# Sums of squares of query and key in a delta-rule layer: one full-precision product replaced by two rounded ones

## The chip, the cores and the metric

The kernel runs on one core of a Trainium2 chip. The metric is the device time of one launch in microseconds. The kernel before took 2027.15 us in the median of three runs (2026.24 to 2029.54).

## The reference, cut to what matters

The program is a stack of two blocks over 512 tokens of width 1024, batch 1, all in float32. The first block has four layers: a gated convolution, an attention with forgetting gates, a gated delta rule ("gdn" in the code), a window attention. The second block has three branches and a feed-forward part. The change touches the third layer alone. There, queries and keys of 8 heads of width 128 are normalised by the root of their sum of squares, before a recurrence in chunks:

```
qkv = jax.nn.silu(causal_conv(qkv, w_conv))
q, k, v = jnp.split(qkv, 3, axis=-1)
q = q * lax.rsqrt(jnp.sum(q * q, axis=-1, keepdims=True) + EPS) * (1.0 / math.sqrt(d))
k = k * lax.rsqrt(jnp.sum(k * k, axis=-1, keepdims=True) + EPS)
o = chunk_gated_delta(q, k, v, g, beta)
```

## The kernel before, in words

Activations lie with the feature on the partition and the 512 tokens along the free dimension. Every large projection is cut into tiles of 128 output features. One tile is eight steps over the input features, and one step is three products of 128x128 by 128x512, since weights and activations are held as a rounded high part and a low part: high x high, high x low, low x high (lines 1934 to 1936, `project`). Weights arrive in pieces of 512 KB (SyncE's queue); GpSimd rounds a piece into `w_hi` (line 412) as soon as TensorE has finished the piece three before it, and VectorE subtracts it from the original into `w_lo` (line 430, through the helper `tt`).

In the third layer each round r of 0 to 8 projects head r (four tiles: query, key, value, gate; steps 0 to 31) and, from r = 1 on, runs the recurrence of head r-1 beside it. No planner decides the order: each engine has its own program, and calls of `fill` in it say after which piece of the recurrence how many steps of the projection (TensorE) or pieces of the work on its tiles (ScalarE, VectorE) follow. Round 0, called the opening below, has no recurrence beside it; VectorE computes the layer's gates there as well (a running sum over the tokens among them). Round 8 has no projection of this layer.

The work on a tile, `gdn_tile`, has one function on each of three engines. On VectorE: evacuate the tile from PSUM with a scaling (`evac`), three taps of a convolution, the halves of `w_lo` (`weight_halves`), and `scaled`, which multiplies query or key by the inverse root. On ScalarE: the first tap, then `Silu`, then for query (part 0) and key (part 1) `Square` into `sq[:, 1, :]`; in the next part's turn the inverse root (`root`, a logarithm and an exponential) of the sum in `ps_aux`. On TensorE: the sum over the 128 partitions is a product of a matrix of ones with `sq[:, 1, :]` in full float32 (through `mm_last`, which cuts the 512 columns into 384 and 128; the profile shows four matmuls for it). It stands in the order of the steps: after step 15 for the query and after step 23 for the key, and in the opening after steps 18 and 25 (`FIRST_SQUARES`). Between step 15 and step 16 of a steady round stand the 64 small products of level 2 of the inversion of the head's triangular matrix; they read the copy of the level before, which ScalarE makes (line 1362, `spare<-ps_att`) right after its square. After step 24 follow the products of level 6.

Each engine takes its instructions in the order written; a wait on a semaphore holds everything behind it on that engine.

Of the kernel before, what the change touches and what calls it, by code (L numbers as in the profile page):

```python
# [15 lines left out]
P = 128  # L16
# [144 lines left out]
def block_program(nc, a, out):  # L161
# [3 lines left out]
    with ExitStack() as ctx:  # L165
# [5 lines left out]
        def s(name):  # L171
            if name not in sems:
                sems[name] = ctx.enter_context(nc.semaphore(name))
            return sems[name]
# [49 lines left out]
        def mat(name):  # L224
            return mats[:, MAT[name], :]
# [76 lines left out]
        sq2 = A(3, T)  # L302
        rstd_final, mix_w = sb("rstd_final", [P, T]), sb("mix_w", [P, ND])
        swa["sin"] = rstd_final[:]
        gate_norm = {"fox_w_f": cols[:, ND:2 * ND], "gdn_w_gates": cols[:, 2 * ND:3 * ND], "ml_w_gates": mix_w[:]}

        def gate_tiles(w, c):
# [47 lines left out]
        LAST_PIECE.update({LAST_FILL + at: (3 + i // BANKS, i % BANKS) for i, at in enumerate((1, 2, 4, 5, 7, 8, 9, 11, 14))})  # L355
        LAST_PIECE[LAST_FILL + 20] = (0, BANKS)
        FOURTH = tile_of("gdn_w_out", BANKS)
        FIRST_SQUARES = {2 * ND + 2: 1, 3 * ND + 1: 2}
        WARM = 22
        JOINED = 4  # L360
        FIRST_SQ = (0, 1, 2, 0, 1, 2, 0, 2)
# [35 lines left out]
        @block.gpsimd  # L397
        def _(pool):
            pool.memset(v_tmp[:, 0:P], 1.0 / D).then_inc(s("mean_set"), 1)
            for n, (w, i, k0, kc, c, _, _, _, _, t) in enumerate(UNITS):  # L400
                if w in GATES:
                    continue
                pool.wait_ge(s(f"w_raw{n % RAW}"), 16 * (n // RAW + 1))
                if ASIDE.get(n) == "fox_w_out":
                    pool.wait_ge(s("sm_scores"), NT * (FOX_H - 1))
                elif ASIDE.get(n) == "gdn_w_out":
                    pool.wait_ge(s("gdn_T"), 5 * (GDN_H - 2) + 4)
                elif ASIDE.get(n) == "swa_w_out":
                    pool.wait_ge(s("sm_scores"), SCORES["swa"] + 4 * (ND - 2))
                elif n >= SPLIT:  # L410
                    pool.wait_ge(s("unit_done"), n - SPLIT + 1)
                pool.tensor_scalar(w_whole(n, kc * c)[0], w_raw(n, kc * c), 1.0, 0.0, mult, add).then_inc(s("w_rounded"), 1)  # L412
# [3 lines left out]
        def _(dve):  # L416
# [12 lines left out]
            def tt(o, p, q, op):  # L429
                return dve.tensor_tensor(o, p, q, op)  # L430
# [42 lines left out]
            def evac(t, dst, n=P, tokens=T, scale=None, ahead=True):  # L473

                ps, freed = take(t, ahead)
                tt(dst, ps[0:n, 0:tokens], (rstd if scale is None else scale)[0:n, 0:tokens], mult).then_inc(s(freed), 1)
                dve.wait_ge(s(freed), reads(t))
# [213 lines left out]
            def gdn_tile(r, part):  # L691

                t = tile_of("gdn_w_in", part * 8 + r)
                dst = F["qkvz"[part]][:, r % 2, :]
                if part == 3:
                    evac(t, dst, ahead=False)
                    yield
                    yield from weight_halves(t)
                    return
                n, j = 3 * r + part, part * 8 + r  # L700
                if n:
                    dve.wait_ge(s("gdn_conv"), n)
                evac(t, F["u"][:, 3:3 + T], ahead=False)

                def scaled():

                    dst = F["qkv"[part - 1]][:, r % 2, :]
                    dve.wait_ge(s("gdn_rn"), 2 * r + part)
                    stt(dst, dst, GDN_SCALE if part == 1 else 1.0, F["n"], mult, mult).then_inc(s("gdn_qk"), 1)

                if part == 2 and r == 0:
                    scaled()
                yield
                if n and r == 0:
                    dve.wait_ge(s("gdn_silu"), n)
                if r == 0:
                    step(ts(F["t"], F["u"][:, 3:3 + T], col("gdn_w_conv", 3 * 24 + j), mult))
                for k in range(3):
                    yield
                    if k == 0 and r:  # L720
                        dve.wait_ge(s("gdn_tap"), n - 2)
                    if k == 1 and r == 0 and part == 2:
                        yield from weight_halves(t)
                    tap = stt(F["t"], F["u"][:, k:k + T], col("gdn_w_conv", k * 24 + j), F["t"], mult, add)
                    if k < 2:
                        step(tap)
                    else:
                        tap.then_inc(s("gdn_conv"), 1)
                yield
                yield from weight_halves(t)  # L730
                if part == 1 or part and r:
                    scaled()
# [31 lines left out]
            def chunks(ap):  # L764

                return ap.rearrange("p (c t) -> p c t", c=NT)
# [24 lines left out]
            def gdn_head(h, fill, more):  # L791
# [8 lines left out]
                    gdn_gate(h - 1)  # L800
                dve.wait_ge(s("gdn_tok"), 2 * h + 1)
                step(tt(chunks(F["kbg"]), chunks(ps_att[:, 1, :]), column(1, h), mult))
                tt(chunks(F["kd"]), chunks(ps_att[:, 1, :]), column(2, h), mult).then_inc(s("gdn_kd"), 1)
                dve.wait_ge(s("gdn_tok"), 2 * h + 2)
                tt(chunks(F["vb"]), chunks(ps_att[:, 2, :]), column(0, h), mult).then_inc(s("gdn_vb"), 1)
                dve.wait_ge(s("gdn_vb"), h + 1)
                if 0 < h < GDN_H - 1:
                    gdn_gate(h - 1)
                if h == GDN_H - 1:
# [535 lines left out]
        def _(act):  # L1345
# [159 lines left out]
            def gdn_tile(r, part):  # L1505
                dst = F["qkvz"[part]][:, r % 2, :]
                if part == 3:
                    return

                def tap():  # L1510

                    t, n, j = tile_of("gdn_w_in", part * 8 + r), 3 * r + part, part * 8 + r
                    act.wait_ge(bank_read(t), reads(t))
                    activation(F["t"], F["u"][:, 3:3 + T], ACT.Copy, scale=col("gdn_w_conv", 3 * 24 + j)).then_inc(s("gdn_tap"), 1)

                if r and part < 2:
                    tap()
                yield
                if part:
                    use(ACT.Exp)  # L1520
                    act.wait_ge(s("gdn_ss"), 2 * r + part)
                    if 2 * r + part > 1:
                        act.wait_ge(s("gdn_qk"), 2 * r + part - 1)
                    root(F["n"], ps_aux[:], "gdn_rn")
                for i in range(4):
                    yield
                    if i == 0 and r and part == 2:
                        tap()
                use(ACT.Silu)
                act.wait_ge(s("gdn_conv"), 3 * r + part + 1)  # L1530
                activation(dst, F["t"], ACT.Silu).then_inc(s("gdn_silu"), 1)
                if part < 2:
                    act.wait_ge(s("gdn_silu"), 3 * r + part + 1)
                    if 2 * r + part:
                        act.wait_ge(s("gdn_ss"), 2 * r + part)
                    activation(sq[:, 1, :], dst, ACT.Square).then_inc(s("gdn_sq"), 1)

            for part in range(2):
                for _ in gdn_tile(0, part):
# [349 lines left out]
        def _(pe):  # L1889
# [216 lines left out]

            def gdn_tile(r, part):
                if part in (1, 2):
                    pe.wait_ge(s("gdn_sq"), 2 * r + part)
                    pe.wait_ge(*aux("gdn_rn", 2 * r + part))  # L2110
                    mm_last(ps_aux[:], mat("ones"), sq[:, 1, :]).then_inc(s("gdn_ss"), 1)

            def four(o, l, r, start=True, stop=True):

# [4 lines left out]
            def gdn_head(h, fill):  # L2119
# [22 lines left out]
                pe.wait_ge(s("gdn_osq"), h)  # L2142
                pe.wait_ge(s("gdn_o"), h)
                four(X, lambda c: blk(k_, c), B("kb")).then_inc(s("gdn_A"), 1)
                pe.wait_ge(s("gdn_kd"), h + 1)
                four(Y, lambda c: blk(k_, c), lambda c: blk(q_, c)).then_inc(s("gdn_A"), 1)
                fill(GDN_FILL["U0"])
                pe.wait_ge(s("gdn_vb"), h + 1)
                fill(1)
                for l in range(1, 7):  # L2150
                    d = 1 << l
# [61 lines left out]
            for r in range(GDN_H + 1):  # L2213
                done = [0]

                def fill(n, r=r, done=done):
                    for _ in range(n):
                        if r < GDN_H and done[0] < 4 * ND:
                            project(1)
                            if r and done[0] % ND == ND - 1:  # L2220
                                gdn_tile(r, done[0] // ND)
                            if r == 0 and done[0] in FIRST_SQUARES:
                                gdn_tile(r, FIRST_SQUARES[done[0]])
                        if r == GDN_H and done[0] in LAST_PIECE:
                            three_one(*LAST_PIECE[done[0]])
                        done[0] += 1
                if r:
                    gdn_head(r - 1, fill)
                else:
                    fill(2)  # L2230
                    sum_squares(2)
                    fill(4 * ND - 2)
                fill(max(0, 4 * ND - done[0]))
# [326 lines left out]
```

## Time and profile before

| | |
|---|---|
| median of the runs | 2027.15 us |
| span of the profiled execution, first to last instruction | 2026.0 us |
| TensorE busy | 2000.9 us, 99% |
| VectorE busy | 1455.5 us, 72% |
| ScalarE busy | 584.3 us, 29% |
| GpSimd busy | 353.2 us, 17% |
| chain that ended last | TensorE 85%, VectorE 9%, ScalarE 4% |

The span is the profiled execution's own time as the profile has it; it lies 1.15 us below the median of the runs. A matmul's duration in the profile holds its drain, which overlaps the next one: two starts tell more than a duration. PE is TensorE, DVE VectorE, ACT ScalarE, POOL GpSimd, SP SyncE. `L1983` and `L430` are lines of helpers that many places call, so a row is told apart by its operands and its time.

### The profile page before, as it was taken

Reading aid. Unit: us, or ns where it says so; the run is one execution under the profiler, and the core shown is the slowest. Engines: PE = TensorE matmul, PEld = TensorE weight load, DVE = VectorE, ACT = ScalarE, POOL = GpSimd, SP = SyncE. Lnnn points to the kernel's source line nnn. Section 1 sums busy time; section 2 is a strip of 40 time slices with the busy share of each in tenths; the row PEclk is TensorE's granted clock in tenths of the full one; section 3 lists DMA queues with packets and bytes.
Section 4 is the critical chain, followed back from the end, with each engine's and each line's share of the span. In section 5 each row is a group of like instructions: output and inputs, shape, how many; then the busy total and the mean of one; then the engine's idle time right before and its main releaser. Section 6 shows DMA issues by size and latency. Waiting matters only on the chain.

```text
span 2026.0 us, 31822 instructions
## 1 busy us (share of the span) xinstructions
PE 2000.9 (99%) x12918; PEld 1608.2 (79%) x12918; DVE 1455.5 (72%) x2281; ACT 584.3 (29%) x1013; POOL 353.2 (17%) x317
## 2 busy tenths in 40 slices
PE   9999999999999999999999999999999999999999
PEld 7888888887777777777888877777888888888887
DVE  6666666667867777678997877576566769849973
ACT  2000122222655454434873233533210010000000
POOL 2121111111110110011112212111112212222221
PEclk9999999999999999999999999999999999999999
DMA  5323322222211121122222323111223323322232
GB/s 184 102 90 99 100 84 78 94 84 75 85 64 54 64 70 58 65 84 84 63 73 84 126 78 99 42 63 48 78 83 94 107 91 104 104 94 94 94 99 89
DMA packets 53361, 173.52 MB, mean 86 GB/s; under 512 B 6464, under 2 KB 6720, under 8 KB 53088
## 3 DMA queue, kind: packets, MB, share of 16 engines
q1 hardware_dynamic: 48112, 161.46, 24.2%
q10 hardware_dynamic: 5104, 10.03, 1.9%
q8 instruction: 103, 1.69, 0.3%
q14 instruction: 42, 0.34, 0.1%
HBM read 169.30 MB, written 2.16 MB: 85 GB/s over the span
## 4 chain that ended last, share of the span: by engine, by line
PE 85%; DVE 9%; ACT 4%; issue 2%; DMA 1%; ACTq 0%; DVEq 0%; SPq 0%
PE ps_lin L1934 24%; PE ps_lin L1936 23%; PE ps_lin L1935 23%; PE ps_att L1983 7%; PE ps_aux L1983 4%; DVE arena L436 3%; ACT arena L1362 2%; DVE arena L430 2%; PE ps_att L1992 1%; DVE w_lo L430 1%; ACT L1368 1%; DVE arena L433 1%; PE ps_lin L1954 1%; PE ps_lin L1956 0%; PE ps_lin L1955 0%
## 5 line engine op out<-in xcount | busy, mean ns | idle before, releaser
L1934 PE MATMUL ps_lin<-xw_hi,w_hi 128*128 128x512 f32 x1704 | 689.9, 405 | 1.2 <-issue 0.6
L1936 PE MATMUL ps_lin<-xw_hi,w_lo 128*128 128x512 f32 x1704 | 665.6, 391 | 0.0
L1935 PE MATMUL ps_lin<-xw_lo,w_hi 128*128 128x512 f32 x1704 | 664.8, 390 | 0.0
L412 POOL TENSOR_SCALAR w_hi<-raw 128x1024 fp32r<-128x1024 f32 (+2 forms) x309 | 348.8, 1129 | 1655.3 <-PE ps_lin L1936 1537.3
L1362 ACT ACTIVATE arena<-arena 128x512 f32<-128x512 f32 (+7 forms) x331 | 206.4, 630 | 750.2 <-DVE arena L430 361.4
L430 DVE TENSOR_TENSOR w_lo<-raw,w_hi 128x1024 fp32r<-128x1024 f32 (+2 forms) x340 | 376.6, 1110 | 45.5 <-POOL w_hi L412 16.9
L1934 PEld LDWEIGHTS ps_lin<-xw_hi,w_hi 128*128 128x128 f32 x1704 | 320.6, 188 | 68.5 <-issue 4.3
L1936 PEld LDWEIGHTS ps_lin<-xw_hi,w_lo 128*128 128x128 f32 x1704 | 320.1, 188 | 68.6
L1935 PEld LDWEIGHTS ps_lin<-xw_lo,w_hi 128*128 128x128 f32 x1704 | 320.9, 188 | 59.3 <-issue 0.5
L430 DVE TENSOR_TENSOR arena<-ps_lin,rstd 128x512 f32<-128x512 f32 (+3 forms) x220 | 147.6, 671 | 182.4 <-PE ps_lin L1936 173.9
L1934 PE MATMUL ps_lin<-y_hi,w_hi 128*128 128x512 f32 (+1 forms) x544 | 205.2, 377 | 0.0
L1935 PE MATMUL ps_lin<-y_lo,w_hi 128*128 128x512 f32 (+1 forms) x544 | 205.0, 377 | 0.0
L1936 PE MATMUL ps_lin<-y_hi,w_lo 128*128 128x512 f32 (+1 forms) x544 | 204.9, 377 | 0.0
L436 DVE SCALAR_TENSOR_TENSOR arena<-arena,cols 128x512 f32<-128x512 f32 x206 | 155.5, 755 | 20.8 <-ACT arena L1362 13.9
L1983 PEld LDWEIGHTS ps_att<-arena 32*32 32x32 f32 (+3 forms) x1872 | 108.0, 138 | 45.5 <-issue 27.4
L1983 PE MATMUL ps_att<-arena 32*32 32x32 f32 (+8 forms) x1872 | 139.8, 249 | 2.0 <-DVE arena L430 0.9
L1934 PEld LDWEIGHTS ps_lin<-y_hi,w_hi 128*128 128x128 f32 x544 | 102.4, 188 | 18.9
L1935 PEld LDWEIGHTS ps_lin<-y_lo,w_hi 128*128 128x128 f32 x544 | 102.4, 188 | 18.8
L1936 PEld LDWEIGHTS ps_lin<-y_hi,w_lo 128*128 128x128 f32 x544 | 102.4, 188 | 18.8
L430 DVE TENSOR_TENSOR x<-x,ps_lin 128x512 f32<-128x512 f32 x63 | 43.2, 686 | 93.0 <-PE ps_lin L1936 87.7
L430 DVE TENSOR_TENSOR arena<-arena 128x512 f32<-128x512 f32 (+5 forms) x136 | 93.4, 694 | 11.9 <-ACT arena L1362 7.9
L1368 ACT ACT_TABLE_LOAD x71 | 91.1, 1283 | 3.8 <-PEq L2554 1.7
(188 smaller groups left out, 1697.2 us busy)
## 6 DMA issues: line engine op xcount, KB each, us to landing
raw<-in_w_up SPq DMA_DIRECT2D x44, 512.0 KB, 3.3
raw<-in_conv_w_in SPq DMA_DIRECT2D x32, 512.0 KB, 3.3
raw<-in_fox_w_in SPq DMA_DIRECT2D x32, 512.0 KB, 3.3
raw<-in_gdn_w_in SPq DMA_DIRECT2D x32, 512.0 KB, 3.3
raw<-in_w_gate SPq DMA_DIRECT2D x24, 512.0 KB, 3.3
raw<-in_swa_w_in SPq DMA_DIRECT2D x20, 512.0 KB, 3.3
raw<-in_w_ml SPq DMA_DIRECT2D x16, 512.0 KB, 4.0
raw<-in_w_down SPq DMA_DIRECT2D x16, 512.0 KB, 3.5
```

The costliest lines, as they stand in the source:

```text
L412: pool.tensor_scalar(w_whole(n, kc * c)[0], w_raw(n, kc * c), 1.0, 0.0, mult, add).then_inc(s("w_rounded"), 1)
L430: return dve.tensor_tensor(o, p, q, op)
L433: return dve.tensor_scalar(o, p, a1, a2, op0, op1) if op1 else dve.tensor_scalar(o, p, a1, None, op0)
L436: return dve.scalar_tensor_tensor(o, p, sc, q, op0, op1)
L1362: return act.activation(o, i, func, **k)
L1368: act.preload_act_table_set(loaded[0])
L1934: pe.matmul(o, wh, hi, start=first and k == 0, stop=False)
L1935: pe.matmul(o, wh, lo, start=False, stop=False)
L1936: ins = pe.matmul(o, wl, hi, start=False, stop=last and k == kc - 1)
L1954: pe.matmul(o, wh, y_hi[:, k, :], start=k == 0, stop=False)
L1983: return pe.matmul(o, l, r, start=start, stop=stop)
L1992: return pe.transpose(o, i, mat("ident")[0:n, 0:n])
```

## The change

ScalarE squares query (or key) twice: once in float32 into `sq[:, 1, :]` as before, and once rounded into `head_sq[0]`, which is the last row of `y_hi`, free at that time. VectorE subtracts the rounded square from the exact one into `head_sq[1]` (last row of `y_lo`), directly behind its evacuation of the next tile. TensorE multiplies both parts, one after the other, by a matrix of ones in the rounded type, `sum_w`, which GpSimd sets at the start of the program. The sum is moved back by one step: after steps 16 and 24, in the opening after 19 and 26. Apart from that one counter (`gdn_kd`) is merged into another (`gdn_vb`), with the same places of release.

```diff
+        sum_w = sb("sum_w", [P, P], f32r)
+        head_sq = y_hi[:, GDN_H - 1, :], y_lo[:, GDN_H - 1, :]
...
-        FIRST_SQUARES = {2 * ND + 2: 1, 3 * ND + 1: 2}
+        FIRST_SQUARES = {2 * ND + 3: 1, 3 * ND + 2: 2}
...
             pool.memset(v_tmp[:, 0:P], 1.0 / D).then_inc(s("mean_set"), 1)
+            pool.memset(sum_w[:].bitcast(f32), 1.0).then_inc(s("mean_set"), 1)
...
                 evac(t, F["u"][:, 3:3 + T], ahead=False)
+                if part:
+                    dve.wait_ge(s("gdn_sq"), 2 * r + part)
+                    tt(head_sq[1], sq[:, 1, :], head_sq[0].bitcast(f32), sub).then_inc(s("gdn_sq_low"), 1)
...
-                tt(chunks(F["kd"]), chunks(ps_att[:, 1, :]), column(2, h), mult).then_inc(s("gdn_kd"), 1)
+                tt(chunks(F["kd"]), chunks(ps_att[:, 1, :]), column(2, h), mult).then_inc(s("gdn_vb"), 1)
...
-                dve.wait_ge(s("gdn_vb"), h + 1)
+                dve.wait_ge(s("gdn_vb"), 2 * h + 2)
...
-                    activation(sq[:, 1, :], dst, ACT.Square).then_inc(s("gdn_sq"), 1)
+                    activation(sq[:, 1, :], dst, ACT.Square)
+                    activation(head_sq[0], dst, ACT.Square).then_inc(s("gdn_sq"), 1)
...
-                    pe.wait_ge(s("gdn_sq"), 2 * r + part)
+                    pe.wait_ge(s("mean_set"), 2)
+                    pe.wait_ge(s("gdn_sq_low"), 2 * r + part)
                     pe.wait_ge(*aux("gdn_rn", 2 * r + part))
-                    mm_last(ps_aux[:], mat("ones"), sq[:, 1, :]).then_inc(s("gdn_ss"), 1)
+                    mm(ps_aux[:], sum_w[:], head_sq[0], True, False)
+                    mm(ps_aux[:], sum_w[:], head_sq[1], False, True).then_inc(s("gdn_ss"), 1)
...
-                            if r and done[0] % ND == ND - 1:
-                                gdn_tile(r, done[0] // ND)
+                            if r and done[0] and done[0] % ND == 0:
+                                gdn_tile(r, done[0] // ND - 1)
```

## Rows read from the trace of the kernel before

**Rows 1.** Stretches (length; busy us of PE, PEld, DVE, ACT, POOL; clock): opening, one steady head.

```profile
514.00:536.00 22.00, 21.46 (x108) 16.95 (x107) 21.13 (x33) 15.19 (x21) 3.46 (x3) 1.00 0.22 71
577.00:620.00 43.00, 42.59 (x625) 32.86 (x623) 31.47 (x61) 22.08 (x33) 4.18 (x5) 1.00 0.19 63
```

**Rows 2.** Order of time (start, duration, engine, operation), opening, both sums.

```profile
519.23 0.64 ACT L1362 ACTIVATE sq<-arena 128x512 f32<-128x512 f32 x1
519.30 0.49 DVE L433 TENSOR_SCALAR arena<-arena,cols 128x512 f32<-128x512 f32 x1
...
525.68 1.03 PE L1983 MATMUL ps_aux<-sq,mats 128*128 128x384 f32 x4
...
526.75 0.60 ACT L1362 ACTIVATE arena<-ps_aux 128x512 f32<-128x512 f32 x1 [0.40 <-PE ps_aux L1983]
...
527.34 0.69 DVE L430 TENSOR_TENSOR arena<-ps_lin,rstd 128x512 f32<-128x512 f32 x1
527.38 0.63 ACT L1362 ACTIVATE arena<-arena 128x512 f32<-128x512 f32 x1
...
528.12 0.69 DVE L436 SCALAR_TENSOR_TENSOR arena<-arena 128x512 f32<-128x512 f32 x1
...
531.38 0.50 PE L1934 MATMUL ps_lin<-xw_hi,w_hi 128*128 128x512 f32 x1 [0.54 <-DVE w_lo L430]
```

**Rows 3.** Order of time around the first sum of a steady head.

```profile
591.43 0.63 ACT L1362 ACTIVATE sq<-arena 128x512 f32<-128x512 f32 x1
...
591.97 0.27 ACT L1362 ACTIVATE spare<-ps_att 128x128 f32<-128x128 f32 x1
...
592.29 0.39 PE L1936 MATMUL ps_lin<-xw_hi,w_lo 128*128 128x512 f32 x1
592.52 1.03 PE L1983 MATMUL ps_aux<-sq,mats 128*128 128x384 f32 x4
592.81 0.68 DVE L430 TENSOR_TENSOR arena<-ps_lin,rstd 128x512 f32<-128x512 f32 x1
592.84 1.05 POOL L412 TENSOR_SCALAR w_hi<-raw 128x1024 fp32r<-128x1024 f32 x1 [8.31 <-PE ps_lin L1936]
...
593.48 0.75 PE L1983 MATMUL ps_att<-spare 32*32 32x32 f32 x64
...
594.16 0.50 PE L1934 MATMUL ps_lin<-xw_hi,w_hi 128*128 128x512 f32 x1
...
595.74 0.46 PE L1983 MATMUL ps_att<-arena 32*32 32x32 f32 x32
```

**Rows 4.** Order of time around the second sum of the same head.

```profile
604.53 0.39 PE L1936 MATMUL ps_lin<-xw_hi,w_lo 128*128 128x512 f32 x1
604.77 1.03 PE L1983 MATMUL ps_aux<-sq,mats 128*128 128x384 f32 x4
605.07 0.69 DVE L430 TENSOR_TENSOR arena<-ps_lin,rstd 128x512 f32<-128x512 f32 x1 [1.16 <-PE ps_lin L1936]
605.09 1.04 POOL L412 TENSOR_SCALAR w_hi<-raw 128x1024 fp32r<-128x1024 f32 x1 [11.20 <-PE ps_lin L1936]
...
605.55 0.47 PE L1934 MATMUL ps_lin<-xw_hi,w_hi 128*128 128x512 f32 x1
...
606.41 0.68 PE L1983 MATMUL ps_att<-arena 64*64 64x64 f32 x8
```

**Rows 5.** VectorE's instructions on `w_lo`, rounds 1 to 7 (ns: least, median, most).

```profile
L430 DVE TENSOR_TENSOR w_lo<-raw,w_hi x56: 677/691/915, 535.6 to 836.8; 128x512 fp32r<-128x512 f32 x56
```

**Rows 6.** Order of time where a subtraction meets GpSimd's rounding.

```profile
706.55 1.04 POOL L412 TENSOR_SCALAR w_hi<-raw 128x1024 fp32r<-128x1024 f32 x1 [12.85 <-PE ps_lin L1936]
707.22 0.91 DVE L430 TENSOR_TENSOR w_lo<-raw,w_hi 128x512 fp32r<-128x512 f32 x1
```

**Rows 7.** Order of time, the longest wait of TensorE, in a later layer.

```profile
1184.71 1.57 PE L1983 MATMUL ps_aux<-sq,mats 128*128 128x384 f32 x4 [2.90 <-ACT sq L1362]
```

**Rows 8.** The stretch behind it (0.72: granted clock).

```profile
1184.00:1190.00 6.00, 5.29 (x17) 4.07 (x17) 3.93 (x6) 2.43 (x4) 0.00 (x0) 0.72 0.51 131
```

More of the change, by code:

```diff
@@ L2144, in gdn_head @@
                 four(X, lambda c: blk(k_, c), B("kb")).then_inc(s("gdn_A"), 1)
-                pe.wait_ge(s("gdn_kd"), h + 1)
+                pe.wait_ge(s("gdn_vb"), 2 * h + 1)
                 four(Y, lambda c: blk(k_, c), lambda c: blk(q_, c)).then_inc(s("gdn_A"), 1)
                 fill(GDN_FILL["U0"])
-                pe.wait_ge(s("gdn_vb"), h + 1)
+                pe.wait_ge(s("gdn_vb"), 2 * h + 2)
                 fill(1)
```

## The prediction

> **What bounds the kernel now.** I read the table of stretches first. In a stretch of the recurrence that covers one head, TensorE is busy 42.59 of 43.00 us, VectorE 31.47, ScalarE 22.08 [rows 1]. So TensorE's queue sets the end, and every wait put into it is lost unless a later wait shrinks by as much. The first stretch differs: while head 0's projections run and there is no recurrence beside them, VectorE is busy 21.13 of 22.00 us and TensorE 21.46 [rows 1]. There both are full, and work that VectorE gains also arrives late at TensorE: one wait of 0.54 us for the low half of a weight shows it already [rows 2]. I then read the order of time around both sums of squares of one steady head (head 1's recurrence beside head 2's projections; the pattern stands seven times) and around both of the opening.
>
> **What is removed and what it gives.** Today's sum of squares occupies TensorE's queue from 604.77 to 605.55, 0.78 us; the step behind it takes 0.86 to the next small product at 606.41 where three rounded products of 0.23 (592.29 to 592.52) and a change of kind of some 0.09 would take 0.78 [rows 3, 4]. So it costs 0.86. Two rounded products in line with projection products cost 2 x 0.23 = 0.46. If nothing waited, each sum would give back 0.40 us, sixteen of them 6.4 us.
>
> **What is added: a longer chain ahead of the sum.** Today the sum needs ScalarE's square only. Afterwards it needs, one after the other: two squares on ScalarE, VectorE's evacuation of the tile that has just been finished (the subtraction stands behind it in VectorE's queue), and the subtraction. The sum has moved back by one projection step only, and a step is 3 x 0.23 = 0.69 us. Everything behind it in TensorE's queue waits too: the projection of the next tile and head h-1's products.
>
> *Second sum of a steady head* (after step 24). The tile's last product starts at 604.53, its evacuation at 605.07 and takes 0.69, to 605.76 [rows 4]. The subtraction reads two SBUF operands, like the subtraction of the weights: 0.691 us in the median of 56, 0.915 at most [rows 5]. The long one is explained by the timeline: GpSimd's rounding runs 706.55 to 707.59, the subtraction beside it starts at 707.22, takes 0.91 and ends 0.54 after GpSimd does [rows 6]. At the place of the new subtraction GpSimd runs too, 605.09 to 606.13 [rows 4], since the same finished tile releases it. So the subtraction ends at 606.13 + 0.54 = 606.67. A hand-over takes about 0.1 (ScalarE's end at 528.01, VectorE's start at 528.12) [rows 2]: TensorE starts at 606.77, where step 24 would leave it free at about 605.46. The pair from a standstill takes 0.46 + 0.1 = 0.56 (estimate), the next small product follows at 606.77 + 0.56 + 0.09 = 607.42 against 606.41 [rows 4]: 1.01 later, the saving counted. Undelayed, the subtraction would end at 605.79 + 0.69 = 606.48 and the loss be 0.82. I take 1.01, because the rows show this very case [rows 6].
>
> The Trainium skill (SBUF — State Buffer, section "SBUF: two separate sides") says that VectorE and GpSimd share a pair of SBUF ports which whoever starts first holds for its whole instruction, VectorE needing it when both its inputs lie in SBUF. By that rule the total below is 2039.9, without it 2036.6. The trace agrees, with the 0.91 us.
>
> *First sum of a steady head* (after step 16). Here 64 small products stand between step 15 and step 16, which is why it loses less. But ScalarE's second square pushes the copy behind it, which those products need: square at 591.43, copy at 591.97 [rows 3], so the spacing is 0.54; the copy moves to 592.51, ends at 592.78 (0.27), and TensorE starts at 592.88 instead of right after 592.52. The small products take 0.68 (593.48 to 594.16), the step half of the 1.58 between 594.16 and 595.74 [rows 3]: free at 594.35. The evacuation ends at 593.49, GpSimd at 593.89 [rows 3], the subtraction 0.54 after it at 594.43, TensorE at 594.53; plus 0.56, 0.69 and 0.09 makes 595.87 against 595.74: 0.13 later. Without GpSimd's hold the subtraction is there by 594.31, nothing waits, and 0.15 is gained.
>
> Seven heads: 7 x (1.01 + 0.13) = 8.0 us; lower bound 7 x (0.82 - 0.15) = 4.7.
>
> *Opening* (head 0). First sum: the square starts at 519.23, the second 0.54 later and ends at 520.41; subtraction 520.51 to 521.20. VectorE's next operation moves from 519.30 to 521.23, 1.93 later [rows 2]; all of it queues up, as VectorE has no idle time here. TensorE loses only about 0.3, being a step further by then. Second sum: the evacuation moves from 527.34 to 529.27 and ends at 529.96, the subtraction ends at 530.68, TensorE starts at 530.78; it has been free since about 526.6 (today's sum starts at 525.68 [rows 2], plus 0.26, plus a step), a stall of 4.1 us. Its second product ends near 531.50 and ScalarE's root starts at 531.54 instead of 526.75: 4.79 later. VectorE's scaling of the key (528.12 today, right behind the root's end) waits for that root, and the weight's low half on which TensorE waits at 531.38 [rows 2] is behind it in VectorE's queue. So the opening gets 4.8 us longer. Lower bound 1.93 + 0.72 = 2.65, VectorE's added work alone, were the root's delay covered; upper 5.8, if GpSimd also holds up that weight's low half (0.5) and the clock takes some 0.5.
>
> **At nothing.** ScalarE's sixteen extra squares besides the copy above: it is idle half of a steady stretch [rows 1]; without that cover 0.54 each. The memset of the ones stands on GpSimd ahead of its wait for the first weight; uncovered it costs at most a 128x512 pass, 0.69 [rows 4]. The exchange of one counter for another releases TensorE at the same instructions as before. TensorE's added wait for the ones is fulfilled from the start.
>
> **Sum.** 4.8 + 8.0 = 12.8 us. The profiled span is 2026.0 us, 1.15 below the median of the runs, which I keep as a constant: 2027.15 + 12.8 = 2039.9. Bounds 2027.15 + 2.65 + 4.7 = 2034.5 and 2027.15 + 5.8 + 9.5 (1.35 a head) = 2042.5.
>
> **Rivals.**
> - *The products alone count* (the other side): the subtraction is there before TensorE wants it, and 16 x 0.40 = 6.4 us are gained: 2020.7. It decides from the point where the subtraction ends before step 24 does, 605.4; for it speaks VectorE's free quarter in a steady stretch [rows 1], against it that the evacuation in front can't start before 605.07 and the two take 1.38 together. 0.08.
> - *Waits swallow each other*: the losses of the steady heads are made good by the recurrence's later waits, which VectorE then meets earlier, and the opening's 4.8 is partly so: no change, 2027 to 2031. TensorE has only 0.41 us idle in a steady stretch [rows 1] to give back. 0.05.
> - *The opening is covered*: only the heads lose, and about 0.3 for the first sum: 2027.15 + 8.3 = 2035.4. For it: TensorE's own queue is long there. Against: the wait of 0.54 shows VectorE already last. 0.15.
> - *The clock falls in the opening's stall.* Rows show one such case: TensorE idle for 2.90 us before 1184.71, and behind it a granted clock of 0.72 over 6 us [rows 7, 8], which is 3.4 us at the lower level of 1.2 GHz (0.28 x 6 / 0.5), worth 1.7. The stall of 4.1 is longer. The five steps behind it (3.4 us) would be slowed, most of it inside the following wait for the weight; if none is covered, 2039.9 + 1.7 = 2041.6. 0.10.
>
> The Trainium skill (TensorE: Matmul & The Clock Gate, "Part 1: The HAM clock gate") says that the low clock is the default and that only activity lifts it. By that rule the last rival is the outcome to expect for any long stall; the trace agrees with its one case.
>
> **How the numbers follow.** The forecast, 2039.9, has 0.62 and a range of its own from 2035.5 to 2042.5. Extended to the covered opening and the lower bounds, 2032.0 to 2043.0 leaves out the first two rivals and a little above. A measurement of this kernel tells 0.2%, 4 us, from no change: slower than 2031.2 is 0.62 + 0.15 + 0.10 = 0.87, within it 0.05, faster 0.08.
>
> **What would show it.** In the changed profile: idle time of TensorE ahead of the products of the ones, released by VectorE's subtraction, about 1.3 us in each of seven heads for the second sum and 0.1 to 0.2 for the first, and about 4 us once in the opening; subtractions of 0.9 us where GpSimd is at work; small products of level 2 about 0.3 us late behind ScalarE's copy; the two products 0.23 apart. Wrong it would be if TensorE showed no idle time there, or if these waits are there and the span is not longer.

## The result, and the profile after

The changed kernel takes 2038.66 us in the median of four runs (2036.23 to 2041.13) against 2026.7 for the kernel before: 1.0057 times as long, 95% interval 1.0044 to 1.007. The forecast was 2039.9. The profiled execution took 2040.88 us, its span 2039.0 against 2026.0: 13.0 us more, where the sum said 12.8. In every run with both numbers the time is 1.74 to 1.92 us above the span, so the forecast's constant of 1.15 was some 0.7 short: the profiled execution before was one of about 2027.8 us, not the median.

The four runs lie in two pairs, 2036.23 and 2036.43 with a mean granted clock of 0.999, and 2040.88 and 2041.13 with 0.997. The profile is of the second pair, and the median lies between the pairs, where no run is. So two accounts are needed: what the change costs without the lower clock, and what the clock adds.

The stretches that answer to [rows 1], opening and one steady head (length; busy us of PE, PEld, DVE, ACT, POOL; clock):

```profile
514.00:536.00 22.00, 16.67 (x70) 12.53 (x68) 17.98 (x29) 13.26 (x20) 3.44 (x3) 1.00 0.08 26
630.00:674.10 44.10, 42.41 (x620) 32.11 (x620) 33.16 (x63) 23.00 (x35) 4.19 (x4) 1.00 0.19 61
```

TensorE, full in the opening before, now does 16.67 of 22.00 us. VectorE is busy 3 us less there too, although its work grew: it waits for ScalarE, 1.23 us for the second square and 2.13 for the root (rows below). The steady head is 1.10 us longer.

**Opening**, the order of time that answers to [rows 2]:

```profile
520.40 0.69 DVE L433 TENSOR_TENSOR y_lo<-sq,y_hi 128x512 fp32r<-128x512 f32 x1 [1.23 <-ACT y_hi L1368]
...
521.20 0.47 PE L1990 MATMUL ps_aux<-y_hi,sum_w 128*128 128x512 f32 x1 [0.45 <-issue]
...
529.11 0.69 DVE L433 TENSOR_TENSOR arena<-ps_lin,rstd 128x512 f32<-128x512 f32 x1
529.84 0.69 DVE L433 TENSOR_TENSOR y_lo<-sq,y_hi 128x512 fp32r<-128x512 f32 x1
530.63 0.47 PE L1990 MATMUL ps_aux<-y_hi,sum_w 128*128 128x512 f32 x1 [3.15 <-issue]
...
531.37 0.60 ACT L1368 ACTIVATE arena<-ps_aux 128x512 f32<-128x512 f32 x1 [3.74 <-PE ps_aux L1990]
...
532.66 0.69 DVE L439 SCALAR_TENSOR_TENSOR arena<-arena 128x512 f32<-128x512 f32 x1 [2.13 <-ACT arena L1368]
...
534.58 2.13 DVE L433 TENSOR_TENSOR w_lo<-raw,w_hi 128x512 fp32r<-128x512 f32 x2
534.91 1.26 POOL L415 TENSOR_SCALAR w_hi<-raw 128x1024 fp32r<-128x1024 f32 x1 [8.93 <-PE ps_lin L1943]
...
536.76 0.50 PE L1941 MATMUL ps_lin<-xw_hi,w_hi 128*128 128x512 f32 x1 [2.01 <-DVE w_lo L433]
```

The subtraction ends at 530.53 and the product that needs it starts 0.10 later. The profile puts the 3.15 us to "issue", that is, to nothing that it sees; the rows show whom it waited for. Root, scaling and weight follow at 531.37, 532.66 and 536.76: 4.62, 4.54 and 5.38 us later than in [rows 2].

**First and second sum of one head** (head 2's recurrence beside head 3's projections), which answer to [rows 3] and [rows 4]:

```profile
645.42 0.26 ACT L1368 ACTIVATE spare<-ps_att 128x128 f32<-128x128 f32 x1
...
645.77 1.05 POOL L415 TENSOR_SCALAR w_hi<-raw 128x1024 fp32r<-128x1024 f32 x1 [8.31 <-PE ps_lin L1943]
...
646.45 0.90 DVE L433 TENSOR_TENSOR y_lo<-sq,y_hi 128x512 fp32r<-128x512 f32 x1
...
647.45 0.47 PE L1990 MATMUL ps_aux<-y_hi,sum_w 128*128 128x512 f32 x1
...
648.79 0.45 PE L1990 MATMUL ps_att<-arena 32*32 32x32 f32 x32
...
658.12 0.69 DVE L433 TENSOR_TENSOR arena<-ps_lin,rstd 128x512 f32<-128x512 f32 x1 [1.16 <-PE ps_lin L1943]
658.15 1.04 POOL L415 TENSOR_SCALAR w_hi<-raw 128x1024 fp32r<-128x1024 f32 x1 [11.33 <-PE ps_lin L1943]
...
658.85 0.88 DVE L433 TENSOR_TENSOR y_lo<-sq,y_hi 128x512 fp32r<-128x512 f32 x1
...
659.83 0.47 PE L1990 MATMUL ps_aux<-y_hi,sum_w 128*128 128x512 f32 x1 [1.15 <-issue]
...
660.46 0.68 PE L1990 MATMUL ps_att<-arena 64*64 64x64 f32 x8
```

Both subtractions are long, 0.90 and 0.88 us, and both end 0.53 to 0.54 us behind GpSimd's rounding (646.82 and 659.19). All sixteen (ns: least, median, most):

```profile
L433 DVE TENSOR_TENSOR y_lo<-sq,y_hi x16: 691/889/1174, 520.4 to 835.4; 128x512 fp32r<-128x512 f32 x16
```

And from the view of waits in the third layer, what TensorE waited ahead of products into `ps_aux` (us in total, times, longest):

```profile
PE ps_aux L1990 <- issue: 11.9, 9, 3.2
```

The nine waits are 0.45 and 3.15 in the opening, 1.45 in one head and 1.15 in six. The first sum of a head has none in this list, but 0.45 us lie between the starts of 647.00 (the product ahead of it) and 647.45, where 0.23 is the usual spacing.

**Lengths by head.** VectorE transposes once per head at the same place in the program, so two starts give a head's length. Before, first and last of the eight:

```profile
543.53 0.45 DVE L822 STREAM_TRANSPOSE arena<-spare 128x256 f32<-128x256 f32 x1
...
846.91 0.45 DVE L822 STREAM_TRANSPOSE arena<-spare 128x256 f32<-128x256 f32 x1
```

After, the first four and the last:

```profile
548.73 0.45 DVE L828 STREAM_TRANSPOSE arena<-spare 128x256 f32<-128x256 f32 x1
...
592.38 0.45 DVE L828 STREAM_TRANSPOSE arena<-spare 128x256 f32<-128x256 f32 x1
...
639.33 0.45 DVE L828 STREAM_TRANSPOSE arena<-spare 128x256 f32<-128x256 f32 x1
...
683.45 0.45 DVE L828 STREAM_TRANSPOSE arena<-spare 128x256 f32<-128x256 f32 x1
...
860.31 0.45 DVE L828 STREAM_TRANSPOSE arena<-spare 128x256 f32<-128x256 f32 x1
```

The opening is 548.73 - 543.53 = 5.20 us longer. The seven heads took 303.38 us and take 311.58: 8.20 more. Together 13.4 of the 13.0; the rest of the program is 0.4 shorter. One head stands out: 639.33 - 592.38 = 46.95, where those behind it take 44.1, the last 44.6, and the one ahead of it 43.65. In it lie a wait of 1.45 us and, right behind, a stretch at the lower clock:

```profile
611.16 0.69 DVE L433 TENSOR_TENSOR arena<-ps_lin,rstd 128x512 f32<-128x512 f32 x1 [1.16 <-PE ps_lin L1943]
...
611.48 1.04 POOL L415 TENSOR_SCALAR w_hi<-raw 128x1024 fp32r<-128x1024 f32 x1 [11.62 <-PE ps_lin L1943]
...
611.89 1.17 DVE L433 TENSOR_TENSOR y_lo<-sq,y_hi 128x512 fp32r<-128x512 f32 x1
...
613.17 0.47 PE L1990 MATMUL ps_aux<-y_hi,sum_w 128*128 128x512 f32 x1 [1.45 <-issue]
```

```profile
613.20:622.00 8.80, 8.80 (x41) 6.98 (x42) 4.10 (x7) 3.61 (x6) 0.00 (x0) 0.61 0.00 0
```

GpSimd's rounding starts 0.32 behind the evacuation there, not with it, so it holds the subtraction for longer, 1.17 us. The granted clock of 0.61 over 8.80 us is some 6.9 us at 1.2 GHz (0.39 x 8.8 / 0.5). In the profiled execution these two, the longer wait and the clock, cost that head 46.95 - 44.1 = 2.85 us. Why the rounding is late there is open.

### The profile page after: what moved, and what is told of

Same layout as the page of the kernel before. It is cut to its first block, busy times and chain, and to the rows that moved or that the text cites. A ratio compares the mean times of both kernels' runs of the same rounds, so it can differ in the third digit from the quotient of the medians.

```text
span 2039.0 us, 31791 instructions
## 1 busy us (share of the span) xinstructions
PE 2002.8 (98%) x12886; PEld 1605.9 (79%) x12886; DVE 1470.5 (72%) x2297; ACT 591.5 (29%) x1029; POOL 353.6 (17%) x318
## 4 chain that ended last, share of the span: by engine, by line
PE 84%; DVE 10%; ACT 4%; issue 2%; DMA 0%; POOL 0%; DVEq 0%; SPq 0%; ACTq 0%; POOLq 0%
PE ps_lin L1941 23%; PE ps_lin L1943 22%; PE ps_lin L1942 22%; PE ps_att L1990 7%; PE ps_aux L1990 4%; DVE arena L439 3%; ACT arena L1368 2%; DVE arena L433 2%; PE ps_att L1999 1%; DVE w_lo L433 1%; DVE arena L436 1%; ACT sq L1368 1%; PE ps_lin L1961 1%; PE ps_lin L1963 0%; PE ps_lin L1962 0%
```

## The experiments

All times are medians; the kernel before was measured beside each on the same chip: 2027.85 us (first four kernels), 2027.45 (e, f, g, i) and 2027.83 (j, k, l).

### The changed kernel again, and its two halves

`a_again` is the changed kernel as it is.

> The changed kernel once more, unaltered, as the control on this chip. Its four runs lay at 2036.2, 2036.4, 2040.9 and 2041.1, and the profiled one shows 6.8 us of low granted clock in head 1's round. Theory (the queue behind the subtraction): two groups again, some 4.4 us apart, the lower one without low clock in that round. Rival (the groups are chance): runs spread evenly between 2036 and 2041, with no tie to the clock.

2040.38 us, 1.0053 [1.004, 1.0065]. The two groups are there again: 2035.99 and 2036.0, then 2040.38 to 2041.25.

`b_opening_old`: the opening as before, heads as changed (in round 0 ScalarE's second square is left out as well, an edit that isn't shown).

```diff
-        FIRST_SQUARES = {2 * ND + 3: 1, 3 * ND + 2: 2}
+        FIRST_SQUARES = {2 * ND + 2: 1, 3 * ND + 1: 2}
...
-                if part:
+                if part and r:
...
+                    if r == 0:
+                        pe.wait_ge(s("gdn_sq"), part)
+                        pe.wait_ge(*aux("gdn_rn", part))
+                        mm_last(ps_aux[:], mat("ones"), sq[:, 1, :]).then_inc(s("gdn_ss"), 1)
+                        return
```

> Round 0 keeps the old full-precision sum at its old places, without a subtraction; rounds 1 to 7 as changed. Theory: the wait of 3.15 us in the opening is gone and the opening's part, which I now read as 5.3 us, with it: 5.3 below the changed kernel, 2031 (no low clock) to 2035. Rival (the opening is covered by what follows): within 1 us of the changed kernel.

`c_heads_old`: the other way round, the new form in round 0 only.

> Round 0 as changed; rounds 1 to 7 keep the old sum at its old places, without second square and subtraction. Theory: only the opening's 5.3 us are left above the kernel before: 2032, and no low clock in the third layer. Rival (the heads carry everything, as 8.0 of the predicted 12.8): 2027 to 2029.

b takes 2035.93 us (1.0032 [1.0019, 1.0044]), c 2032.57 (1.0022 [1.0013, 1.0031]). Against the kernel before that is 8.1 for the heads and 4.7 for the opening, 12.8 together, and both at once cost 12.5. b too has two groups, 2032.2 and 2036.0; its lower one puts the heads at 4.4 us, not 8.1. With the lower groups of a and b the sum is 4.4 + 4.7 = 9.1 against 8.1, so the halves add up within 1 us. b holds the memset and the merged counter, and its first transpose comes at 543.40, before at 543.53: these two terms were rightly put at nothing.

### What holds the second sum: `d_sub_first`

The subtraction goes ahead of the evacuation in VectorE's queue, nothing else.

```diff
-                evac(t, F["u"][:, 3:3 + T], ahead=False)
                 if part:
                     dve.wait_ge(s("gdn_sq"), 2 * r + part)
                     tt(head_sq[1], sq[:, 1, :], head_sq[0].bitcast(f32), sub).then_inc(s("gdn_sq_low"), 1)
+                evac(t, F["u"][:, 3:3 + T], ahead=False)
```

> The changed kernel with one swap on VectorE: the subtraction stands ahead of the tile's evacuation instead of behind it. Nothing is added or removed. Theory: in rounds 1 to 7 the waits of 1.15 us before the second sum go, the first sum loses only ScalarE's later copy, so a head gains 0.4 + 0.1 instead of losing 1.1: 7 x 0.5 = 3.5 below the kernel before; the opening loses 0.7 more than in the changed kernel, 6.0 in all; together 2026.7 - 3.5 + 6.0 = 2029. The subtraction then takes 0.69 us in the second place, as GpSimd is idle there. Rival (the added work itself costs, not its place in the queue): 2035 to 2039, waits of 1 us remain.

2030.23 us (1.0014 [1.0005, 1.0023]): 10.2 less than the median of the changed kernel on the same chip, and 5.8 less than its lower group, by a swap of two instructions. One head in order of time:

```profile
608.86 0.69 DVE L433 TENSOR_TENSOR y_lo<-sq,y_hi 128x512 fp32r<-128x512 f32 x1
...
609.88 0.69 DVE L433 TENSOR_TENSOR arena<-ps_lin,rstd 128x512 f32<-128x512 f32 x1 [0.33 <-PE ps_lin L1943]
...
610.38 0.39 PE L1990 MATMUL ps_aux<-y_hi,sum_w 128*128 128x512 f32 x1
...
613.59 2.33 DVE L439 SCALAR_TENSOR_TENSOR arena<-arena,cols 128x512 f32<-128x512 f32 x3 [1.44 <-ACT arena L1368]
...
615.95 0.29 DVE L874 COPY arena<-ps_att 128x128 f32<-128x128 f32 x1
...
616.29 0.49 PE L1990 MATMUL ps_aux<-arena 128*128 128x128 f32 x2 [0.41 <-DVE arena L874]
```

The subtraction takes 0.69, since GpSimd isn't at work yet, is done 0.83 us before the sum's turn, and the sum waits for nothing. What is late next stands in the last three rows: three taps of the convolution (2.33 us), which themselves wait for ScalarE's chain behind the second sum, stand ahead of the copy of the values (L874), and TensorE waits 0.41 us for that copy. The opening gained nothing by the swap: there the first transpose comes at 549.14.

### Is it only the distance: `g_sum_step_later`

The opening as before; evacuation first as in the changed kernel; the sums one further step back.

```diff
-                            if r and done[0] and done[0] % ND == 0:
+                            if r and done[0] > 1 and done[0] % ND == 1:
```

> Head 0 in the old form; in rounds 1 to 7 the order on VectorE is that of the changed kernel (evacuation, then subtraction), and the sums come one projection step later still, after steps 17 and 25. Theory (the wait behind VectorE is only moved, since the root, the logarithm and the copy of the values hang on the second sum): the 1.15 us before the second sum falls to about 0.45, but a wait of 0.6 to 1.0 us opens before the product that takes VectorE's copy of the values; the time is 2031 to 2033, the fastest runs of b_opening_old (2032.2) or a little less. Rival (the distance between subtraction and sum is all): the head gets 0.69 us shorter, 2032.2 - 7 x 0.69 = 2027.4, and no new wait opens.

2032.37 us (1.0023 [1.0014, 1.0032]), the time of b's lower group. No wait stands at the sum, but two stand behind it in each head:

```profile
611.11 0.49 PE L1993 MATMUL ps_att<-spare,arena 128*128 128x128 f32 x2 [0.88 <-ACT arena L1368]
...
613.60 0.49 PE L1993 MATMUL ps_aux<-arena 128*128 128x128 f32 x2 [0.41 <-DVE arena L874]
```

The theory holds that the wait only moves, its place was wrong: the larger wait comes at a copy of ScalarE's, which stands behind root and tap in that engine's queue. A product moved later in TensorE's order gains nothing if the chain behind it has no slack.

### Taking the next wait away: e, f, i, j, k

`e_sub_first_opening_old` joins b and d.

> Head 0's two sums in the old form, and in rounds 1 to 7 VectorE's subtraction stands ahead of the evacuation. Theory (the two costs of the change are the opening's later weight and the second sum's wait behind the evacuation and GpSimd, and they add): the time of d_sub_first, 2030.2, less what the old opening gave in b_opening_old against a_again, 3.8 us between their fastest runs (5.6 by the first transpose), so 2024.6 to 2026.4; the heads begin about 42.8 us apart, and one wait of 0.41 us a head stands before the product that takes VectorE's copy of the values. Rival (the recurrence's later waits take back whatever the sums give): 2027 to 2028.5, the time of the kernel before, with that wait longer than 0.41. No 6.8 us stretch at the lower clock in either case.

2024.25 us (0.9983 [0.9974, 0.9992]): the rounded sums now gain 3.2 us over the kernel before. The two costs were separate and are both gone; heads are mostly 42.83 us apart. In the profiles the seven heads take 300.31 us against 303.38, but an undisturbed head only 42.83 against 43.0: most of the gain is that heads of 43.57 to 43.84 us, three in the kernel before, don't occur here (more on them below).

`f_second_square_later` also lets the recurrence's copy go between ScalarE's two squares:

```diff
                         activation(sq[:, 1, :], dst, ACT.Square)
+                        yield
                         activation(head_sq[0], dst, ACT.Square).then_inc(s("gdn_sq"), 1)
```

> As e_sub_first_opening_old, and in rounds 1 to 7 ScalarE's second square yields its place to the copy of the recurrence behind the first, so that the copy leaves ScalarE some 0.54 us earlier. Theory (the second square's place in ScalarE's queue delays the 64 small products and the chain of logarithm, exponential and taps behind them): the small products begin about 0.3 us earlier and the 0.41 us wait before the copy of the values shrinks to about 0.1; 7 x 0.3 = 2.1 us less than e_sub_first_opening_old. Rival (the wait of 0.41 is VectorE's own queue, three taps ahead of the copy): the wait stays, and the time stays within 0.7 us of e_sub_first_opening_old; or the sum comes later than TensorE wants it and a wait of up to 0.5 us opens there instead.

2025.99 us (0.9992 [0.9984, 1.0001]), 1.7 more than e, where 2.1 less was expected. In the profiles f's seven heads are 1.4 us longer than e's; another 1.0 lies in the later layer, where the clock behind the wait of [rows 7] fell further in f (0.62 over 8 us, 0.79 in e). The first sum of a head in f:

```profile
635.89 1.58 DVE L433 TENSOR_TENSOR y_lo<-sq,y_hi 128x512 fp32r<-128x512 f32 x1
635.89 1.04 POOL L415 TENSOR_SCALAR w_hi<-raw 128x1024 fp32r<-128x1024 f32 x1 [8.31 <-PE ps_lin L1947]
...
637.57 0.47 PE L1994 MATMUL ps_aux<-y_hi,sum_w 128*128 128x512 f32 x1 [0.27 <-issue]
```

The copy did go earlier, but the later square let the subtraction start in the same instant as GpSimd's rounding instead of just before it. It took 1.58 us: GpSimd's 1.04 and 0.54 behind it. In `j_sub_first_tap_behind` (below; e's order of squares) the same pair meets the other way round:

```profile
634.71 0.68 DVE L433 TENSOR_TENSOR y_lo<-sq,y_hi 128x512 fp32r<-128x512 f32 x1
...
634.75 1.56 POOL L415 TENSOR_SCALAR w_hi<-raw 128x1024 fp32r<-128x1024 f32 x1 [8.30 <-PE ps_lin L1946]
```

Here VectorE started 0.04 us ahead, and it is GpSimd's 1.05 that becomes 1.56. The Trainium skill (SBUF — State Buffer, section "SBUF: two separate sides") says that whichever of the two starts first keeps the shared ports for its whole instruction and the other is blocked; these two traces show it in both directions, and 0.04 us decided it.

`i_tap_behind_copy` is f with VectorE's last tap held back until the first copy of the values is made:

```diff
-                fill(1)
+                fill(1, held=True)
                 for c in range(NT):
```

> As f_second_square_later, and the last convolution tap that VectorE does ahead of the copies of the values is held back until behind them, so that the copy can start one tap (0.78 us) earlier. Theory (VectorE's queue in front of that copy is what is late next): no wait of 0.4 us before the product that takes the copy, 7 x 0.41 = 2.9 us less than e_sub_first_opening_old and 0.7 to 2.9 less than f_second_square_later. Rival (the copy isn't VectorE's queue's fault but stands behind ScalarE's chain; or the held tap is missing later, where the convolution's end releases the next tile): the wait stays, or the same length appears before a later product of the recurrence, and the time is that of f_second_square_later or up to 3 us more.

2021.23 us (0.9969 [0.9957, 0.9981]). The wait of 0.40 is gone, but heads are 42.41 apart instead of 43.14: 0.73 each, more than the wait. So two further kernels: j is e with the held tap, k is the kernel before with the held tap and nothing else.

> As e_sub_first_opening_old (both squares of ScalarE one behind the other again, subtraction ahead of the evacuation, head 0 in the old form), with the last tap held back behind the copy of the values. Theory (VectorE's queue ahead of that copy is the next bound, whatever ScalarE's order): the 0.40 us wait before the copy's product goes away in each of seven heads, heads 42.4 us apart as in i_tap_behind_copy, 2024.25 - 7 x 0.40 = 2021.4. Rival (in e_sub_first_opening_old the logarithm and the exponential behind the second sum come some 0.3 us earlier already than in i_tap_behind_copy, so more is free): 42.1 us apart, about 2019. Other rival (the tap was late only with the staggered squares): 2024.

> The kernel before, with nothing changed but the last tap held back behind the copy of the values. Theory (in the kernel before, the copy came in time, 11.03 to 11.32 ahead of a product that did not wait, so the tap costs nothing there; the gain of j_sub_first_tap_behind needs the rounded sums): 2027 to 2028, the same as before, heads still 43.0 to 43.8 us apart. Rival (the whole gain of i_tap_behind_copy over the kernel before is the tap's, and the rounded sums give nothing): 2021 to 2023.

j takes 2019.51 us (0.996 [0.9947, 0.9972]), with heads mostly 42.08 apart: the first rival's distance. It is the fastest of all, 8.3 us under the kernel before beside it. k takes 2023.74 (0.998 [0.9971, 0.9988]), where neither expectation stood: the tap alone gives 4.1 us, in a kernel whose profile listed no wait at that copy. The rows of before, and then of k, one head each:

```profile
610.89 0.40 PE L1936 MATMUL ps_lin<-xw_hi,w_lo 128*128 128x512 f32 x1
611.03 0.29 DVE L868 COPY arena<-ps_att 128x128 f32<-128x128 f32 x1
...
611.38 0.38 PE L1983 MATMUL ps_aux<-arena 128*128 128x128 f32 x1
```

```profile
609.41 0.29 DVE L868 COPY arena<-ps_att 128x128 f32<-128x128 f32 x1
...
610.07 0.40 PE L1936 MATMUL ps_lin<-xw_hi,w_lo 128*128 128x512 f32 x1
...
610.30 0.38 PE L1983 MATMUL ps_aux<-arena 128*128 128x128 f32 x2
```

From the projection's last product to the next are 0.23 us in k and 0.49 in the kernel before: a wait of 0.26 us that no view lists, because the modelled end of the product ahead, 0.40 behind its start, covers it. "No wait" had been read from the view of waits; two starts would have shown it. The rest of the 0.55 by which k's undisturbed heads are shorter (42.45 against 43.0) comes before the second copy.

So by the medians the tap brings 4.1 of j's 8.3 us, and the rounded sums 4.2 (j against k). The profiles give the sums less: the seven heads take 296.04 us in j and 298.61 in k, 2.6 less, and 1.3 of the rest lies in the later layer, where the clock in j did not fall behind the wait that answers to [rows 7]:

```profile
1177.32 1.10 PE L1993 MATMUL ps_aux<-sq,mats 128*128 128x384 f32 x4 [2.91 <-ACT sq L1368]
```

The forecast's price of 0.40 us for each pair, 0.80 a head, isn't reached even here: an undisturbed head is 0.37 shorter in j than in k (0.17 in e than in the kernel before). Counted from the head's transpose, the small product behind the first sum comes 0.19 us earlier than in k, the one behind the second 0.60, so that the second pair gives its full 0.41; but the product that takes the second copy of the values comes only 0.37 earlier, and that remains to the head's end.

### The clock: `l_sub_first_head_2`

The changed kernel, with the subtraction first in round 2 alone, where the 1.45 us stood.

```diff
-                evac(t, F["u"][:, 3:3 + T], ahead=False)
+                if r != 2:
+                    evac(t, F["u"][:, 3:3 + T], ahead=False)
...
+                if r == 2:
+                    evac(t, F["u"][:, 3:3 + T], ahead=False)
```

> The changed kernel, with the subtraction ahead of the evacuation in the round of head 2's projections alone; there stood the wait of 1.45 us, and behind it the 6.8 us at the lower clock. Theory (that wait, the longest before any second sum, brings the lower clock, and the clock makes the two groups of times, 2036.0 and 2040.4 us in a_again): no wait in that round, the clock stays up there, and all runs lie at or 1 to 2 us below the lower group, 2034 to 2036, none near 2040. Rival (the drop does not hang on this wait; the shares of work around any of the later waits of 1.15 do): it appears in the next round that has such a wait, and about half the runs stay near 2039 to 2040.

2037.59 us (1.0048 [1.0034, 1.0062]), 2035.2 to 2038.35. In the profiled execution the wait is gone, the clock stays at 1.00 in that round, the head takes 42.83 us, and no run lies near 2040, which three of a's five do. But the clock fell in the opening instead, behind a wait of 3.16 us (the second row is round 2):

```profile
528.00:536.00 8.00, 5.34 (x13) 4.20 (x14) 5.17 (x10) 3.23 (x7) 0.00 (x0) 0.60 0.03 7
...
612.00:622.00 10.00, 9.28 (x63) 7.05 (x62) 6.62 (x13) 6.49 (x9) 0.36 (x1) 1.00 0.00 1
```

In the changed kernel's own profile that opening stretch has 1.00 behind 3.15 us, in a and c it has 0.79. In this one execution the theory is right on the place; on the time it is too low, as four of the five runs lie above 2036. The execution is also the fastest of the five, and of the 5.7 us by which its span is shorter than the changed kernel's, 1.7 lie behind the heads: in the later layer its clock stayed up behind the wait of [rows 7]. Where the clock of the other four was low can't be told without a trace of each. That stays open, and so does what makes the two groups of the changed kernel's runs, since no execution of its lower group was profiled.

## Why the prediction was right in its time, and where it was not

*Steady heads, by the row: right.* From the transpose of its head, the first sum was to start at 8.12 us, the small product behind the second sum 1.14 later than before. The profile has 647.45 - 639.33 = 8.12 and, for the small product, 660.46 - 639.33 = 21.13 against 606.41 - 586.41 = 20.00 (the transpose of that head before is at 586.41): 1.13. Behind the first sum the small product comes 9.46 after the transpose, 9.33 before, the 0.13 of the forecast; ScalarE's copy comes 6.09 after it, 5.56 before, since the second square stands ahead of it. The hold by GpSimd, chosen over the price without it, is in every one of the fourteen subtractions of the heads (0.88 us and more). Two details were a little off: the wait at the second sum is 1.15 us, 1.3 was named, and the two products of a sum behind a wait start 0.31 us apart, not 0.23.

*Seven times that: mis-sized.* Where the clock stays up, a changed head takes 44.1 us, against 43.0 in [rows 1]. But in the profiled execution three of the seven heads before took 43.57 to 43.84, with a wait such as

```profile
641.16 0.32 PE L1983 MATMUL ps_att<-spare 32*32 32x32 f32 x14 [0.49 <-issue]
```

in each, and a fourth wait of 0.37 stands in another. In the changed kernel's seven heads such waits are not there, and the term of 8.0 us measures 5.35 in the profile without the 2.85 of the longer wait and the clock, and 4.4 between b's lower group and the kernel before (that group's mean granted clock is 1.0, most runs before have 0.999, so 4.4 may be too little). The step that failed is the multiplication of one undisturbed head by seven, against a kernel whose heads are not all undisturbed. It was no accident of one execution: c, with the old heads, has three such waits (0.83, 0.51, 0.60 us), and k three (0.26, 0.46, 0.37). Their cause is not shown: no instruction in the trace releases them. Each of these nine waits lies between two packets of the DMA queue that the profile calls "instruction": one begins 2.25 to 2.5 us before the wait's end, the next 1 us behind it. But such a pair also begins at 770.0 in the kernel before, where nothing waits; that queue is a candidate, no more.

*Opening: right in kind, its size between 4.5 and 5.6.* The stall was 3.15, not 4.1, since TensorE had waited 0.45 and 0.48 us on the way; but the root came 4.62 us late (4.79 forecast), and that is what counted. In the changed kernel's profile GpSimd also held the weight's low half, the 0.5 us of the upper bound, which makes 5.20. In a and c the first transposes come 4.67 and 4.51 us later than before; there GpSimd's rounding starts only at 536.64 and 536.47, after that weight was done. c's 4.7 by the times agrees with the forecast's 4.8.

*The clock: a rival that came, mostly in another place.* It was given 0.10 for the opening's stall and 1.7 us. In the opening it did fall in three of the four profiled executions that had this wait (a, c, l), but it cost nearly nothing: the slow products lie inside the following wait for the weight, as the rival's text allowed. It cost more where the forecast had not looked, behind the 1.45 us of round 2: 2.85 us in the profile, 0.3 of them the longer wait. The two groups of a's runs are 4.4 apart; what makes up the difference isn't shown. The Trainium skill (TensorE: Matmul & The Clock Gate, "Part 1: The HAM clock gate") says that only activity lifts the clock from its low level; the traces agree for the stretches behind these waits, where it rose while TensorE was at work (busy 8.80 of the 8.80 us). But the length of the wait does not decide whether it falls, as 0.61 followed a wait of 1.45 us, and 1.00 one of 3.15.

So the 12.8 is near the 13.0 by luck, through two misses of opposite sign: 8.0 for heads that cost about 5, and nothing in the sum for a clock that cost nearly 3. In the faster pair of runs the change costs some 9 us (2036.3 against 2026.7 to 2027.85), inside the forecast's range.

*The other rivals.* The products alone did not count, because the subtraction came after the tile in VectorE's queue; in d it comes before, and the gain is there, up to the next wait. The waits did not swallow each other, and the opening was not covered (c).

## What to carry to other kernels

A cheaper instruction on the bound engine pays only if what feeds it is there at its old time: count the queue ahead of each producer, and put a small producer that the bound engine awaits ahead of work that it doesn't await yet, here by a swap of two lines worth 10 us by the medians, the clock's share included, and 6 against the faster group of the changed kernel's runs. When that wait goes, look at the next one in the same chain before judging the idea; here a tap that delays both kernels gave as much as the rounded sums, and with it moved an undisturbed head gained 0.37 us by them instead of 0.17, of the 0.80 that the products alone would give. Multiply a head's price by the number of heads only after reading the length of every head, and take a gap on TensorE from two starts, not from the list of waits.

## What the runs showed of the hardware

- VectorE and GpSimd block each other in both directions: 0.69 became 1.58 us when GpSimd's 1.04 us rounding started at the same time, and GpSimd's 1.05 became 1.56 when the subtraction was 0.04 us ahead. The evacuation from PSUM beside the same rounding keeps its 0.68 to 0.69 us.
- The lower clock followed a wait of 1.45 us in all three profiled executions that had one in that round (0.61 over 8.80 us in the first), and did not always follow one of about 3: none behind 3.15 us in the changed kernel's opening, none in j and l behind the wait that answers to [rows 7] (2.91 and 2.90 us), though it fell behind that wait in the other eleven profiled executions. From the last head's transpose to the end j and l take 1177.65 and 1177.0 us, ten of the others 1178.5 to 1179.4: the fall there goes with 1 to 2 us. At the lower clock products follow each other 0.43 us apart instead of 0.23.
- In the opening a lower clock need not delay what follows: in a and c the products that release GpSimd were slower, its rounding came after the weight's subtraction instead of on top of it, and the first transpose came 0.5 to 0.7 us earlier than in the changed kernel's own profile, at 1.00; in l, with the longest low stretch, 0.4 later.
